# Scan inputs and outputs transposed by SyncE's DMAs, and three small changes of loads and of a last norm tile, in a hybrid decoder block

**Trace summary.** The page is one execution under the profiler, slowest core; times in us unless marked ns, Lnnn a source line. Parts: engine busy times, 40 slices in busy tenths (PEclk is TensorE's granted clock), DMA queues, the critical chain, the costliest instruction groups (busy, mean ns, idle before and its releaser), DMA issues.

```text
span 1435.8 us, 19879 instructions; the slowest of 8 cores (1424.4 to 1435.8 us)
## 1 busy us (share of the span) xinstructions
PE 1382.2 (96%) x6760; PEld 631.7 (44%) x6760; DVE 691.7 (48%) x1055; ACT 400.2 (28%) x682; POOL 140.0 (10%) x243
## 2 busy tenths in 40 slices
PE   5999999999999999999979999999999999999996
PEld 2444444444444444444434444444444444444442
DVE  4776534398468221136642122345966751122477
ACT  1114123422335211124321111233232441111344
POOL 2100000000002110000120100000000111100010
PEclk9999999999999999999989999999999999999998
DMA  9996663343734798413499983313555458862221
GB/s 146 151 173 116 110 172 89 59 73 61 132 75 81 132 157 147 82 29 80 107 171 168 194 178 62 89 27 63 89 104 103 74 95 141 148 129 39 59 81 67
DMA packets 89360, 152.60 MB, mean 106 GB/s; under 512 B 55728, under 2 KB 60848, under 8 KB 86576
## 3 DMA queue, kind: packets, MB, share of 16 engines
q0 software_dynamic: 27600, 106.97, 44.8%
q1 hardware_dynamic: 61664, 44.36, 11.8%
HBM read 235.45 MB, written 10.49 MB: 171 GB/s over the span
## 4 chain that ended last, share of the span: by engine, by line
PE 79%; DVE 10%; DMA 5%; issue 3%; ACT 2%; POOL 1%; DVEq 0%; SPq 0%; ACTq 0%; POOLq 0%
PE psall L851 35%; PE psall L864 19%; PE psall L921 4%; PE psall L1036 4%; PE psall L967 3%; DVE arena L1294 3%; PE psall L931 2%; PE psall L1074 2%; PE psall L1041 2%; PE psall L911 2%; PE psall L1049 2%; DMA arena<-x_t 2%; DMA arena<-conv_w_b 1%; DMA arena<-arena 1%; DVE arena L1321 1%
## 5 line engine op out<-in xcount | busy, mean ns | idle before, releaser
L851 PE MATMUL psall<-arena 128*128 128x512 bf16 x2800 | 607.6, 379 | 7.1 <-DMA arena<-arena 2.7
L851 PEld LDWEIGHTS psall<-arena 128*128 128x128 bf16 x2800 | 272.9, 98 | 338.4 <-issue 12.0
L1515 DVE TENSOR_TENSOR arena<-arena,psall 128x512 bf16<-128x512 f32 x176 | 120.7, 687 | 390.4 <-PE psall L851 357.4
L864 PE MATMUL psall<-arena 128*128 128x512 bf16 x1408 | 307.2, 380 | 0.0
L1170 ACT ACTIVATE arena<-psall 128x512 f32<-128x512 f32 x176 | 104.9, 598 | 476.1 <-PE psall L851 414.6
L864 PEld LDWEIGHTS psall<-arena 128*128 128x128 bf16 x1408 | 138.3, 98 | 167.3 <-issue 2.3
L1321 DVE SCALAR_TENSOR_TENSOR arena<-arena,psall 128x1024 f32<-128x1024 f32 x48 | 58.5, 1218 | 131.8 <-PE psall L864 130.0
L1294 DVE TENSOR_TENSOR arena<-arena 128x16 f32<-128x16 f32 (+8 forms) x188 | 99.1, 527 | 21.4 <-ACT arena L1265 2.7
L1343 DVE SCALAR_TENSOR_TENSOR arena<-arena 128x1024 f32<-128x1024 f32 x63 | 80.9, 1284 | 41.0 <-POOL arena L737 36.8
L717 POOL DMA_DIRECT2D arena<-ffn_w_in x84 | 44.8, 537 | 469.0 <-PE psall L851 385.9
L737 POOL TENSOR_TENSOR arena<-arena 128x1 f32<-128x1 f32 x64 | 45.8, 716 | 439.4 <-ACT arena L1122 433.2
(11 more groups left out here) (130 smaller groups left out, 856.0 us busy)
## 6 DMA issues: line engine op xcount, KB each, us to landing
arena<-ffn_w_in POOLq DMA_DIRECT2D x87, 512.0 KB, 7.6
arena<-ffn_w_out POOLq DMA_DIRECT2D x8, 1536.0 KB, 16.2
arena<-ffn_w_out POOLq DMA_DIRECT2D x8, 1280.0 KB, 15.9
arena<-x SPq DMA_DIRECT2D x16, 512.0 KB, 13.1
arena<-mix_w_g_ssm POOLq DMA_DIRECT2D x16, 512.0 KB, 6.2
out<-arena SPq DMA_DIRECT2D x15, 512.0 KB, 3.0
arena<-mix_w_cc_ch POOLq DMA_DIRECT2D x8, 512.0 KB, 5.2
arena<-mix_w_g_conv POOLq DMA_DIRECT2D x8, 512.0 KB, 5.3
```

The source lines that it names most:

```text
L851: ins = pe.matmul(bank(key), lhsT=w[:, k, c0:c0 + 128], rhs=XT[:, th, k, :], start=k == 0, stop=k == 7)
L864: ins = pe.matmul(bank(key, h), lhsT=H[:, s // 4, k, (s % 4) * 128:(s % 4) * 128 + 128], rhs=WOUT[:, k, h * 512:(h + 1) * 512], start=k == ...
L1515: free(dve.tensor_tensor(H[:, th, f, :], TMPA[u % 2], bank(("fu", m, st, f, th)), ALU.mult), ("fu", m, st, f, th))
```

**Old kernel.**

| what | before |
|---|---|
| time, median of 3 (range) | 1437.78 us (1434.47 to 1437.84) |
| the profiled execution: its time, its span | 1436.83 us, 1435.8 us (core 5) |
| spans of the 8 cores | 1424.4 to 1435.8 us |
| TensorE matmuls busy | 1382.2 us, 96% of the span |
| VectorE, ScalarE, GpSimd busy | 691.7, 400.2, 140.0 us |
| transposing DMAs from SyncE | 47, median 3.1 us from issue to landing |
| mean busy share of the DMA engines, 270 to 280 and 280 to 290 us (scan inputs, half 0) | 0.21, 0.63 |
| the same, 355 to 365 and 365 to 375 us (scan outputs, half 0) | 0.63, 0.97 |
| the same, 715 to 729 us (from half 0 to half 1) | 1.10; granted clock 0.84 |

**Reference program.**

```python
def token_mixer(h, ...):
    cb, cc, ch, su, g_conv, g_ssm = split(h @ w_in)
    z = causal_depthwise_conv(cc * ch, conv_w, conv_b)
    y_conv = (cb * z) @ conv_w_out
    s = gelu(s5_scan(su, ...))          # 32 groups of 16 channels, 64 states each
    ga, gb = split(s @ w_glu)
    y_ssm = ga * sigmoid(gb)
    return (sigmoid(g_conv) * y_conv + sigmoid(g_ssm) * y_ssm) @ w_out

x = layer_norm(ALPHA * x + 0.5 * swiglu(x, ffn1_w_in, ffn1_w_out), ...)
x = layer_norm(ALPHA * x + token_mixer(x, ...), ...)
x = layer_norm(ALPHA * x + 0.5 * swiglu(x, ffn2_w_in, ffn2_w_out), ...)
e = (p @ ple_w_in) * sigmoid(x @ ple_w_gate)
x = layer_norm(ALPHA * x + e, ...)
# D_MODEL 1024, SEQ 2048, D_FF 2816, PLE_DIM 256; x and p float32
```

**Modification.**

- The scan's inputs ("ut") and outputs ("st") are turned by four transposing DMAs each per half, issued by SyncE, in place of TensorE, PSUM and the copies of ScalarE and VectorE. Each waits for the last writer of its source. Four semaphores each tell of the landing. STM is laid out by group of 128 channels, ST_ in four separate pieces: two where TMPA lies, two where SBF lies.
- TensorE's first items after the input projection are reordered, since "ut" is gone.
- Norm tile (0, 2, 7), the last before the step from half 0 to half 1, is turned on TensorE as (1, 2, 7) was already.
- The first unit of the second four tiles of half 0 runs gate and up on the first half of k, then on the second, as the first unit did.
- GpSimd issues the second load of p, and that of the next half's x, ahead of work that stood before them in its order.

```diff
-ON_PE = {(1, 2, 7)}
+ON_PE = {(0, 2, 7), (1, 2, 7)}
...
-    out += [("ut", m, q) for q in range(4)]
-    out += [("e", m, 0)] + cc(1, 0) + gt(0, 0) + cc(1, 1) + gt(0, 1)
+    out += [("ch", m, 1, 0), ("e", m, 0), ("cc", m, 1, 0)]
+    out += gt(0, 0) + cc(1, 1) + gt(0, 1)
...
-    out += [("st", m, 0), ("st", m, 1)] + gt(7, 1) + cv(7, 1) + [("st", m, 2), ("st", m, 3)]
+    out += gt(7, 1) + cv(7, 1)
...
-        marks.append((PSN["pe", m, 3], ("pt", m, 1)))
-    marks.append((PSN["pe", 0, 3], ("xt",)))
+        marks.append((PSN["pg", m, 3] - 0.5, ("pt", m, 1)))
+    marks.append((PSN["pg", 0, 3] - 0.5, ("xt",)))
...
         if (ln, s) == (1, 0):
+            out += [("ut", m, q) for q in range(4)] + [("st", m, q) for q in range(4)]
             out.append(("gb", m, 1))
...
-    STM = view(R1o + 48 * KB, BF16, [8, 512])
-    ST_ = view(R1o + 56 * KB, BF16, [4, 1024])
+    STM = view(R1o + 48 * KB, BF16, [4, 8, 128])
+    ST_ = [view(o, BF16, [1024]) for o in (TO, TO + 2 * KB, R1o + 56 * KB, R1o + 58 * KB)]
...
+            elif kind == "ut":
+                q = item[2]
+                wait_freed(sp, ("su", m, 7))
+                sp.dma_start_transpose(out=UT[:, 8 * q:8 * q + 8, :],
+                                       in_=SU4[:, 8 * q:8 * q + 8, :, :].rearrange("p g s j -> p (g s j)")
+                                       ).then_inc(s_ut[q], 16)
+            elif kind == "st":
+                q = item[2]
+                wait_freed(sp, ("y", m, q))
+                full(sp, ("y", m, 1))
+                sp.dma_start_transpose(out=ST_[q].rearrange("p (t c) -> p t c", t=8),
+                                       in_=STM[:, q, :, :].rearrange("p t c -> p (t c)")).then_inc(s_st[q], 16)
...
-        def hidden_first():
+        def hidden_first(th):
...
-            keys = [("fg", 0, 0, 0, 0), ("fu", 0, 0, 0, 0)]
-            pe.wait_ge(s_wfirst, 16)
-            pe.wait_ge(s_xta[0], 16)
+            keys = [("fg", 0, 0, 0, th), ("fu", 0, 0, 0, th)]
+            if th == 0:
+                pe.wait_ge(s_wfirst, 16)
+            pe.wait_ge(s_xta[th], 16)
...
         def block_inputs(key):
             _, m, q = key
-            wait_freed(pe, ("ut", m, q))
+            pe.wait_ge(s_ut[q], 16 * (m + 1))
...
             if ft == 0 and th == 0:
                 for kt in range(4):
-                    wait_freed(pe, ("st", m, kt))
+                    pe.wait_ge(s_st[kt], 16 * (m + 1))
...
             if th == 0 and ft == 0:
-                full(act, ("ut", m, 3))
+                for i in range(4):
+                    act.wait_ge(s_ut[i], 16 * (m + 1))
...
             if ln == 1 and s == 0:
-                full(dve, ("st", m, 3))
+                for i in range(4):
+                    dve.wait_ge(s_st[i], 16 * (m + 1))
```

More of the change, by code:

```diff
@@ L98, in turned @@
     return [("t", m, ln, s)] if (m, ln, s) in ON_PE else []
+E_AFTER_1 = {4: (0, 1), 5: (2, 3), 6: (4, 5), 7: (6,)}
 def psum_order():
@@ L120, in psum_order @@
             out.append(("o", m, 1, s))
-            for i in ({4: (0, 1), 5: (2, 3), 6: (4,), 7: (5, 6)}, {4: (0, 1), 5: (2, 3), 6: (4, 5), 7: (6,)})[m].get(s, ()):
+            for i in ({4: (0, 1), 5: (2, 3), 6: (4,), 7: (5, 6)}, E_AFTER_1)[m].get(s, ()):
                 out += [("pg", m, i), ("pe", m, i)]
@@ L235, in dve_order @@
         out += [("rot", m, 2)] + cv(2, 0) + cv(2, 1) + cv(5, 0) + cv(3, 0) + cv(3, 1) + [("rot", m, 3)] + cv(5, 1)
-        out += [("carry", m)] + cv(6, 0) + cv(6, 1) + cv(7, 0) + [("st", m, 1)] + cv(7, 1) + [("st", m, 3)]
+        out += [("carry", m)] + cv(6, 0) + cv(6, 1) + cv(7, 0) + cv(7, 1)
         ga = [("ga", m) + u for u in MERGE_UNITS]
@@ L312, in act_order @@
         out += [("su", m, s) for s in range(7)]
-        out += xt(0, 7) + ch(0, 0) + [("su", m, 7)] + ch(0, 1) + [("ut", m, q) for q in range(4)]
+        out += xt(0, 7) + ch(0, 0) + [("su", m, 7)] + ch(0, 1)
         out += [("vh", m, 0)] + ch(1, 0) + gt((0, 0)) + ch(1, 1) + gt((0, 1)) + [("vh", m, 1)] + ch(2, 0) + ch(2, 1) + gt((1, 0))
@@ L317, in act_order @@
         out += gt((6, 0)) + [("y", m, 0), ("y", m, 1)] + gt((6, 1)) + [("y", m, 2), ("y", m, 3)] + gt((7, 0))
-        out += [("st", m, 0)] + gt((7, 1)) + [("st", m, 2)]
+        out += gt((7, 1))
         gs = [("gs", m) + u for u in MERGE_UNITS]
@@ L335, in act_order @@
             nxt = [("f", 1, 0, f_, th) for f_, th in ffn_units(1, 0)]
-            out += sq(2, 7) + tg(5) + xb(2, 7) + sq(3, 5) + tg(6) + sq(3, 6) + nxt[:1] + tg(7) + sq(3, 7) + nxt[1:]
+            out += sq(2, 7) + tg(5) + xb(2, 7) + sq(3, 5) + tg(6) + sq(3, 6) + nxt[:1] + xt(2, 7) + tg(7)
+            out += sq(3, 7) + nxt[1:]
         else:
@@ L604, in build_program @@
     s_xd = [sem("xb_transposed%d" % i) for i in range(8)]
+    s_ut = [sem("u_transposed%d" % i) for i in range(4)]
+    s_st = [sem("s_transposed%d" % i) for i in range(4)]
     s_ptan = sem("pro_act")
@@ L815, in hidden_first @@
                 if h == 1:
-                    pe.wait_ge(s_ws[0], 16)
-                    pe.wait_ge(s_xt[0], 16)
+                    if th == 0:
+                        pe.wait_ge(s_ws[0], 16)
+                    pe.wait_ge(s_xt[th], 16)
                 for i in range(2):
                     for k in range(4 * h, 4 * h + 4):
-                        ins = pe.matmul(bank(keys[i]), lhsT=WS8[0][:, k, 128 * i:128 * i + 128], rhs=XT[:, 0, k, :],
+                        ins = pe.matmul(bank(keys[i]), lhsT=WS8[0][:, k, 128 * i:128 * i + 128], rhs=XT[:, th, k, :],
                                         start=k == 0, stop=k == 7)
@@ L826, in hidden @@
             _, m, st, f, th = key
-            if (m, st, f, th) == (0, 0, 0, 0):
+            if (m, st, f) == (0, 0, 0):
                 if key[0] == "fg":
-                    hidden_first()
+                    hidden_first(th)
                 return
@@ L840, in hidden @@
                 pe.wait_ge(s_xt[th], 64 if th == 1 else 32)
-            if gate and m == 0 and st == 0 and u == FIRST[0, 0]:
-                pe.wait_ge(s_xta[1], 16)
             if gate and st == 1 and (u == 0 or u == FIRST[m, 1]):
@@ L848, in hidden @@
             for k in range(8):
-                if gate and m == 0 and st == 0 and u == FIRST[0, 0] and k == 4:
-                    pe.wait_ge(s_xt[1], 16)
                 ins = pe.matmul(bank(key), lhsT=w[:, k, c0:c0 + 128], rhs=XT[:, th, k, :],
@@ L1017, in scan_out @@
             ins.then_inc(s_full, 2)
[L1019 to L1026, removed]
         def ssm_gates(key):
@@ L1038, in ssm_gates @@
                 for kt in range(4):
-                    wait_freed(pe, ("st", m, kt))
+                    pe.wait_ge(s_st[kt], 16 * (m + 1))
             for k in range(4):
-                ins = pe.matmul(bank(key, 1), lhsT=wgb[:, k, :], rhs=ST_[:, k, hs], start=k == 0, stop=k == 3)
+                ins = pe.matmul(bank(key, 1), lhsT=wgb[:, k, :], rhs=ST_[k][:, hs], start=k == 0, stop=k == 3)
             ins.then_inc(s_full, 1)
@@ L1048, in ssm_value @@
             for k in range(4):
-                ins = pe.matmul(bank(key), lhsT=w[:, k, :], rhs=ST_[:, k, th * 512:(th + 1) * 512],
+                ins = pe.matmul(bank(key), lhsT=w[:, k, :], rhs=ST_[k][:, th * 512:(th + 1) * 512],
                                 start=k == 0, stop=k == 3)
@@ L1093, in pe_program @@
                  "t": transposes,
-                 "su": ssm_in, "ch": conv_in, "cc": conv_in, "cb": conv_gate, "ut": u_transposed,
-                 "e": block_inputs, "gt": mix_gate, "cv": conv_out, "y": scan_out, "st": s_transposed,
+                 "su": ssm_in, "ch": conv_in, "cc": conv_in, "cb": conv_gate,
+                 "e": block_inputs, "gt": mix_gate, "cv": conv_out, "y": scan_out,
                  "gs": ssm_gates, "ga": ssm_value, "mo": mix_out, "pg": ple_gate, "pe": ple_in}
@@ L1204, in conv_first_term @@
                            bias=CW[:, ct, 3:4], scale=CW[:, ct, 2:3]).then_inc(s_z0, 1)
[L1206 to L1210, removed]
         def mix_gate(key):
@@ L1230, in gelu @@
                 ins = act.activation(
-                    out=STM[:, :, 128 * q:128 * q + 128].rearrange("p t (g two i) -> p two g t i", two=2, i=16)[:, par],
+                    out=STM[:, q, :, :].rearrange("p t (g two i) -> p two g t i", two=2, i=16)[:, par],
                     in_=bank(key, par).rearrange("p (g t i) -> p g t i", g=4, t=8),
@@ L1234, in gelu @@
             free(ins, key)
[L1236 to L1239, removed]
         def ssm_gates(key):
@@ L1273, in act_program @@
         steps = {"f": silu, "pt": tables_pt, "cast": tables_cast, "sq": square, "xb": cast, "t": to_x_t,
-                 "su": ssm_in, "ch": conv_value, "vh": conv_first_term, "ut": u_transposed, "gt": mix_gate,
-                 "y": gelu, "st": s_transposed, "gs": ssm_gates, "tg": ple_gate}
+                 "su": ssm_in, "ch": conv_value, "vh": conv_first_term, "gt": mix_gate,
+                 "y": gelu, "gs": ssm_gates, "tg": ple_gate,
+                 }
```

(2 more changed lines are left out.)

**Forecast.** The prediction took TensorE to bound the kernel nearly everywhere, by its own work and few waits. About 17 us taken away less 12 us added made it some 5 us faster: 1432 us, range 1419 to 1448.

**Outcome.** New time over old: 1.0399, so slower.

| what | before | after |
|---|---|---|
| time, median (range) | 1436.9 us (1434.5 to 1437.8) | 1495.3 us (1488.4 to 1496.7) |
| ratio of the times, 95% interval | | 1.0399 (1.0374 to 1.0423) |
| the profiled execution's span | 1435.8 us | 1495.7 us |
| TensorE matmuls busy | 1382.2 us | 1374.3 us |
| transposing DMAs, packets of SyncE's queue | 47, 61664 | 62, 77504 |

The kernel is 58.4 us slower. TensorE has less to do and the span is longer, so the time went into waits.

What follows compares the result with a forecast made beforehand.

Steps and rivals of the forecast that it cites:

- gain of 17 us: Whole kernel: sum of the work and waits taken away at norm tile, p loads, first units, scan outputs and inputs.
- cost of 12 us: Whole kernel: 10 us for the scan outputs' waits with some clock loss, plus 1 us per half for the inputs.
- 4 to 5 us of wait per half: Scan outputs: TensorE's expected wait per half for the last two transposing DMAs, which can be issued only after the gelu.
- strongest way to the other side: Scan outputs: all four transposes like the 13.49 us one, 9 us wait and 3 us clock per half, 1446 us; slower 0.32.
- 1 us per half: Scan inputs: the cost added by turning them with transposing DMAs, 1 us in each half.
- total of 10 us: Scan outputs: cost over both halves, from 4 to 5 us of wait per half with some loss of clock.
- 9 us gained: Last norm tile before the next half: TensorE transposes and a ScalarE copy replace a 13.49 us DMA, gaining 9 us.
- 7 for the norm tile: Last norm tile: 9 us gained, of which 2 are given back because the loads behind it get less time.
- some 5 for p: Loads of the p tiles: issuing them earlier ends most of the 5.3 us of waits for them.
- 1 for the first units: First units: their new order gives about 1 us.
- 3.6 + 1 us: Scan transposes leaving TensorE: 3.6 us gained in all on the outputs and 1 us on the inputs.
- the rival: Scan outputs: the strongest way to the other side, 24 us of cost and 1446 us; slower was given 0.32.

Runs made afterwards that it cites:

- the three small changes alone: The kernel before plus the norm tile turned on TensorE, earlier p loads and the first units' new order, scan transposes left on TensorE: 1430.9 us, ratio 0.995.

**Why the prediction was wrong.**

The prediction was 1432 us, 5 us faster than before, from a gain of 17 us and a cost of 12 us. Measured were 1495.3 us, 58.4 us slower. The gain came to 11.4 us once the transposes had no loads beside them (1436.9 - 1425.5), and the cost to 1495.3 - 1425.5 = 69.8 us. So it is the cost that was mis-sized, by more than five times.

**The main cause.** The change puts the transposing DMAs where GpSimd issues weight loads, and beside these loads they are slow. TensorE then waited 71.9 us for them on the slowest core: 53.8 us for the scan's outputs (32.4 to 53.8 us over the cores) and 18.1 us for its inputs. With GpSimd's loads held until the transposes had landed, and nothing else changed, neither wait was left and the kernel took 1425.5 us instead of 1495.3 us. With the loads held beside the outputs alone it took 1448.4 us.

**The step that failed first: the outputs, "4 to 5 us of wait per half".** The prediction had the neighbouring 2 MB load and the 13.49 us of one transfer beside such loads in view, and still let the last two transposes land some 9 us after the gelu's end: 4.6 us until TensorE needs them, and 4 to 5 us of wait. The 4.6 us was right (the gelu ended at 368.35 us, TensorE was ready at 373.10 us). But the last transpose landed at 399.47 us, 31.1 us after the gelu, and the waits were 26.5 and 27.3 us. Even the strongest way to the other side, 9 us of wait per half, took each of four transposes to be as slow as the one. They queue instead: SyncE stood 20.3 us in the issue of the second and 9.3 us in that of the third, so the slow times added up to 36.4 us, where four alone need 9.4 us. The prediction also counted only the 2 MB load. With only the two 0.5 MB loads held that GpSimd issues just before TensorE needs the outputs, the kernel took 1467.6 us: they cost 27.7 us on top of the 2 MB load, and that load 19.2 us.

**The second failed step: the inputs, "1 us per half".** Loads were issued here too, two within half a microsecond of the first transpose and a third 3 us later. The first of the four took 13.8 us to land instead of 3.1, TensorE waited 9.9 us, and the first matmuls after it ran at half speed. With the inputs alone on DMAs the kernel took 1452.0 us, 21.1 us more than with the three small changes alone (1430.9 us). The prediction gave no load beside the inputs as a reason for or against its 1 us. The mean DMA share of 0.21 from 270 to 280 us before says little: those loads were issued at 275.3 to 278.7 us there, and from 280 to 290 us the share was 0.63.

**The clock, a small part.** The granted clock was 0.62 on the mean from 372 to 399 us, where TensorE stood still, and the first four matmuls afterwards took 1.87 us where eight take 1.73 us at full clock. The eight matmuls after the outputs' wait took 3.2 us, so about 1.5 us was lost. After the inputs' wait 32 matmuls took 7.1 us, where the same kinds take some 4.0 us later on: about 3 us. Both are estimates from the first half on core 0. The prediction named this loss, and its total of 10 us left at most 1 us per half for it.

**The last norm tile, "9 us gained", brought about half a microsecond.** From the unit ahead of the transposes to the unit after the gate, core 0 took 17.7 us before (718.17 to 735.85 us) and 17.1 us after (741.80 to 758.93 us). The transposes on TensorE were quick, but the copy out of PSUM is ScalarE's, and ScalarE works in order. The timeline after the change:

```profile
745.26 0.61 PE L894 MATMUL psall<-arena 128*128 128x128 bf16 x8
...
748.44 0.20 ACT L1114 ACTIVATE arena<-arena 128x1 f32<-128x1 f32 x1 [4.08 <-DVE arena L1306]
...
748.73 1.15 ACT L1116 ACTIVATE arena<-arena 128x1024 bf16<-128x1024 f32 x1
...
750.21 0.60 ACT L1167 ACTIVATE arena<-psall 128x512 f32<-128x512 f32 x1
750.70 1.02 ACT L1129 ACTIVATE arena<-psall 128x1024 bf16<-128x1024 bf16 x1
...
752.08 4.42 PE L1071 MATMUL psall<-arena 128*128 128x512 bf16 x10 [6.21 <-ACT arena L1129]
```

The transposes ended at 745.9 us; the copy (L1129) began at 750.7 us, behind the square of another norm tile (L1114 and L1116), for which ScalarE had waited 4.08 us for VectorE, and a silu (L1167). TensorE waited 6.2 us for ScalarE in place of 8.2 us for a DMA, and again started at half speed (ten matmuls in 4.42 us). The prediction priced the copy at its own length and left out the queue ahead of it.

**What held.** The loads of p issued earlier ended all 5.3 us of waits for them; at the last norm tile of the second half the wait for ScalarE's cast grew by 2 us, from 3.3 to 5.3 us. The three small changes alone took the kernel to 1430.9 us, 6.0 us under before, where about 13 us were counted for them (7 for the norm tile, some 5 for p, 1 for the first units). Turning the scan's inputs and outputs off TensorE is worth what was counted for it, once no loads are beside the transposes: 1430.9 - 1425.5 = 5.4 us against 3.6 + 1 us. And the direction of the rival was right: it had 24 us of cost from the outputs, and holding the loads away from them gave back 46.9 us (1495.3 - 1448.4), about 23 us per half and not 12.

The waits and the work together give the loss. In the profiled executions 71.9 us of waits for the scan's transposes came in, 5.3 us for p went, 2.0 us went at the one norm tile and 2.0 us came at the other, and TensorE was busy 7.9 us less: 58.7 us, beside 59.9 us between the two spans. The two profiles are of different cores, so this closes only roughly.

The Trainium skill, "DMA: Bandwidth & Descriptors", section on queues, rings and completion order, says that each DMA engine takes turns between the queues that have work for it, one packet at a time. The trace agrees in part: beside the loads a transpose's packet took 79 ns instead of 21 ns, and two 0.5 MB loads took 24.3 us to landing where they took 8.5 us before, but the 2 MB load beside transposes took 16.1 us against 16.2 us before. No run here shows the order of the packets. A row of the rules for kernel authors on the same page, on DMA transposes that must be serialized so that they do not corrupt each other, ends: "A transpose next to ordinary DMAs needs nothing". That is said of the data. For time, the 69.8 us between 1495.3 and 1425.5 us show that it can need something.

**What to carry to other kernels.**

Before moving work from a busy engine to the DMA engines, list every transfer that is issued within some tens of microseconds of it, by any queue, small ones too. If several transfers share one queue, price the last of them, with all slow. A load with slack can be held until the urgent transfers have landed: here that was worth 69.8 us and turned a loss into a gain, and TensorE's list of waits then has none for the held weights. And when a step moves from a queue to an engine that works in order, look at what stands ahead of it there.

**What the runs showed of the hardware.**

- The issue of a transposing DMA took SyncE 1.2 to 1.6 us when no loads were beside it, and up to 20.3 us beside loads. The next one was issued only after that. What the issue waits for is not shown.
- Transposes and loads together move less than loads alone: 88 GB/s on the mean from 372 to 399 us with the engines' share at 1.23, against 177 GB/s at a share of 0.97 in the kernel before from 365 to 375 us. Why the transposes' packets take so much longer (79 ns against 21 ns) stays open.
- The loads do not always pay for it. A 2 MB load beside four transposes landed in 16.1 us, as without them, while the transposes' median rose from 3.1 to 8.7 us. Two 0.5 MB loads beside them took 24.3 us instead of 8.5 us.
- Four transposes of 128 x 1024 bf16 with no loads beside them went out in 5.37 us and had landed within 8.8 us of the first issue, one alone in 3.1 us.
